# Order of the gate products, and the moment at which x is split again, in a streaming encoder layer

**Profiler page.** The page is one execution under the profiler, slowest core; times in us unless marked ns, Lnnn a source line. Parts: engine busy times, 40 slices in busy tenths (PEclk is TensorE's granted clock), DMA queues, the critical chain, the costliest instruction groups (busy, mean ns, idle before and its releaser), DMA issues. The chain is left out here.

```text
span 1680.4 us, 46726 instructions
## 1 busy us (share of the span) xinstructions
PE 1596.8 (95%) x20178; PEld 1301.9 (77%) x20178; DVE 829.2 (49%) x1156; ACT 879.6 (52%) x1834; POOL 516.1 (31%) x366
## 2 busy tenths in 40 slices
PE   6999999999999999999979999999999998899999
PEld 5788888888887888899957777777777776677787
DVE  5345444444444511122245776776776676544432
ACT  6466666666665511222355776677677575224420
POOL 3423121221220032212233654664565463400000
PEclk9999999999999999999999999999999998999999
DMA  6322111212113723433351232232223224276652
GB/s 240 104 61 91 71 59 51 67 55 71 54 53 120 246 83 119 153 113 89 118 195 54 75 99 67 75 91 75 75 80 86 61 92 164 95 292 227 215 177 76
DMA packets 136301, 184.43 MB, mean 110 GB/s; under 512 B 59153, under 2 KB 88337, under 8 KB 135842
## 3 DMA queue, kind: packets, MB, share of 16 engines
q1 hardware_dynamic: 129186, 170.83, 31.8%
q10 hardware_dynamic: 6912, 10.62, 1.8%
HBM read 122.42 MB, written 59.55 MB: 108 GB/s over the span
## 5 line engine op out<-in xcount | busy, mean ns | idle before, releaser
L677 PE MATMUL a_ps_proj<-a_w_hi,a_x_hi 128*128 128x512 f32 x384 | 156.8, 408 | 0.0
L677 PE MATMUL a_ps_proj<-a_w_hi,a_x_lo 128*128 128x512 f32 x384 | 151.1, 394 | 0.0
L677 PE MATMUL a_ps_proj<-a_w_lo,a_x_hi 128*128 128x512 f32 x384 | 150.5, 392 | 0.0
L587 DVE SCALAR_TENSOR_TENSOR a_stage<-a_ps_s,a_new_bias 128x256 f32<-128x256 f32 x64 | 27.2, 424 | 235.4 <-PE a_ps_s L704 235.4
L2446 PE MATMUL r_ps_gate<-gate_w_hi,gate_x_hi 128*128 128x512 f32 x272 | 120.4, 443 | 7.3 <-PEq L66 3.4
L1181 DVE SCALAR_TENSOR_TENSOR j_out<-j_ps,j_rest,j_part 128x512 f32<-128x512 f32 (+2 forms) x45 | 29.0, 644 | 170.4 <-ACT j_last_cols L1125 127.7
L2446 PE MATMUL r_ps_gate<-gate_w_lo,gate_x_hi 128*128 128x512 f32 x272 | 112.9, 415 | 0.0
L362 POOL TENSOR_TENSOR a_xT<-a_xT,a_row 128x1024 f32<-128x1024 f32 x17 | 40.3, 2372 | 234.4 <-DMA a_row<-scratch_rstd 225.4
L470 ACT ACTIVATE a_stage<-a_stage,a_small 128x640 f32<-128x640 f32 (+4 forms) x128 | 95.8, 752 | 1.2 <-DVE a_small L595 1.2
L1055 POOL TENSOR_TENSOR j_v_prev<-j_v_prev,shift_x 128x512 f32<-128x512 f32 x17 | 22.8, 1339 | 228.0 <-DMA j_v_prev<-scratch_v_raw 215.1
L704 PEld LDWEIGHTS a_ps_s<-a_kT,a_qT 64*128 64x128 f32 x592 | 60.2, 187 | 33.4 <-issue 28.3
(11 more groups left out here) (409 smaller groups left out, 4736.0 us busy)
## 6 DMA issues: line engine op xcount, KB each, us to landing
a_xT<-in_x_T SPq DMA_DIRECT2D x17, 512.0 KB, 3.3
scratch_xT<-a_xT SPq DMA_DIRECT2D x17, 512.0 KB, 2.6
raw<-scratch_xT SPq DMA_DIRECT2D x17, 512.0 KB, 5.6
scratch_gates<-r_gate_out SPq DMA_DIRECT2D x34, 256.0 KB, 3.0
z_gate<-scratch_gates SPq DMA_DIRECT2D x17, 512.0 KB, 3.8
a_x<-in_x_prompt SPq DMA_DIRECT2D x16, 512.0 KB, 3.3
o_x<-in_x_prompt SPq DMA_DIRECT2D x14, 512.0 KB, 4.5
out_y_prompt<-o_y SPq DMA_DIRECT2D x14, 512.0 KB, 2.9
```

The lines of the kernel that those rows point to most:

```text
L587: nc.vector.scalar_tensor_tensor(out=out[:, :, OLD:WIN], in0=ps_new, scalar=SCALE, in1=new_bias[:, 2 * c:2 * c + 2, :], op0=ALU.mult, op1= ...
L677: mm = nc.tensor.matmul(ps_proj[:], a[n % 2][:, k, :], w[:, k, g * AW:(g + 1) * AW], start=(k == 0 and i == 0), stop=(k == KT - 1 and i == 2))
```

**Timings so far.**

| | before |
|---|---|
| median of 3 runs | 1674.86 us (1671.25 to 1682.24) |
| profiled execution, its own time | 1682.24 us |
| its span | 1680.4 us |
| busy TensorE matmul | 1596.8 us (95%) |
| busy VectorE | 829.2 us (49%) |
| busy ScalarE | 879.6 us (52%) |
| busy GpSimd | 516.1 us (31%) |
| granted TensorE clock, mean | 0.984 |

**Computes.**

```python
proj = rms_norm(h_p, norm_gain[l]) @ w_in[l]           # (1, 2048, 1024) @ (1024, ...)
att, rcols, g_r = split_projection(proj)
q, k, v, g_a = attn_qkv(att, q_norm_gain[l], k_norm_gain[l])
o_a = chunk_band_attention(q, k, v, rel_pos_bias[l])
o_r, S_p = rwkv_branch(rcols, prev, S0, g_r, *rw)       # ends in y * silu(g_r)
z = concatenate([o_a * silu(g_a), o_r], axis=-1)
h_p = h_p + z @ w_out[l]
```

**Patch.** The three products of a block k are now made one after the other, where before all 16 products with x_hi came first and the 8 with x_lo last. The first product of each output waits for the first half of x_lo, and the thirteenth for the second half. ScalarE rounds the next x after the second gate copy (place 32.6) and waits for the last gate product of the tile before; it did so at place 26 and waited for the last product with x_hi, by a semaphore of its own, which is gone. The first gate copy moves from place 11.3 to 12.4 in ScalarE's order, behind `y_mat` and `y_cross` of the third solver level. GpSimd and VectorE no longer wait for the last gate product themselves before they write x_lo.

```diff
--- before.py
+++ after.py
@@ -1395,7 +1395,7 @@
             "y_sum", "y_centred", "y_sq", "y_var", "y_log", "y_rstd", "y_scaled", "y_gained", "y_based",
             "v_bonus", "out", "ps_y")}
         w_written, w_ready, q_written, z_ready, y_ready = sem("w_written"), sem("w_ready"), sem("q_written"), sem("z_ready"), sem("y_ready")
-        y_crossed, x_hi_read = sem("y_crossed"), sem("x_hi_read")
+        y_crossed = sem("y_crossed")
         rhs_written, rhs_ready, u_written, u_ready = sem("rhs_written"), sem("rhs_ready"), sem("u_written"), sem("u_ready")
         s_written, s_added, state_ready, o_stored = sem("s_written"), sem("s_added"), sem("state_ready"), shared.o_stored
         go_loaded, x_half_loaded, y_stored = sems2("go_loaded"), sems2("x_half_loaded"), shared.y_stored
@@ -1770,7 +1770,6 @@
 
             def split_x(t):
 
-                wait(pool, gate_written, 2 * t)
                 for i in range(2):
                     ks = slice(4 * i, 4 * i + 4)
                     pool.wait_ge(x_hi_ready, 2 * t + i + 1)
@@ -1898,7 +1897,7 @@
             def split_x(t):
 
                 act.wait_ge(gate_x_loaded[t % 2], 16 * (t // 2 + 1))
-                wait(act, x_hi_read, t)
+                wait(act, gate_written, 2 * t)
                 for i in range(2):
                     ks = slice(4 * i, 4 * i + 4)
                     nc.scalar.activation(x_hi[:, ks, :], x_raw[t % 2][:, ks, :], ACT.Copy).then_inc(x_hi_ready, 1)
@@ -1911,13 +1910,12 @@
                 nc.scalar.activation(gate_out[j][:], ps_gate[:], ACT.Copy).then_inc(gate_copied, 1)
 
             def gates(t, u, mode):
-                yield 11.3
-                copy_gates(t, 0)
+                for j in range(2):
+                    yield (12.4, 32.5)[j]
+                    copy_gates(t, j)
                 if t < DEC:
-                    yield 26
+                    yield 32.6
                     split_x(t + 1)
-                yield 32.5
-                copy_gates(t, 1)
 
             def first_gates(t, u, mode):
                 for i in range(4, 8 if t == 0 else 4):
@@ -2145,7 +2143,6 @@
                 if t == 1:
                     yield 31.6
                     dve.wait_ge(x_hi_ready, 4)
-                    dve.wait_ge(gate_written, 2)
                     nc.vector.tensor_tensor(x_lo[:], x_raw[1][:], x_hi[:].bitcast(F32), ALU.subtract).then_inc(x_lo_ready, 2)
 
             def add_x(n, j):
@@ -2433,19 +2430,16 @@
             def gate_products(t, j, first, n):
 
                 for i in range(first, first + n):
-                    k, m = divmod(i, 2) if i < 2 * KT else (i - 2 * KT, 2)
+                    k, m = divmod(i, 3)
                     if i == 0:
+                        pe.wait_ge(x_lo_ready, 2 * t + 1)
                         wait(pe, gate_copied, 2 * t + j)
-                    if m == 0 and k % 4 == 0:
-                        pe.wait_ge(x_hi_ready, 2 * t + k // 4 + 1)
-                    if m == 2 and k % 4 == 0:
-                        pe.wait_ge(x_lo_ready, 2 * t + k // 4 + 1)
+                    if i == 12:
+                        pe.wait_ge(x_lo_ready, 2 * t + 2)
                     if t == 0 and m == 0 and k % 2 == 0:
                         pe.wait_ge(w_lo_ready, 4 * j + k // 2 + 1)
                     x, w = ((x_hi, w_hi), (x_hi, w_lo), (x_lo, w_hi))[m]
                     mm = nc.tensor.matmul(ps_gate[:], x[:, k, :], w[:, j, k, :], start=i == 0, stop=i == 3 * KT - 1)
-                    if j == 1 and i == 2 * KT - 1:
-                        mm.then_inc(x_hi_read, 1)
                 if first + n == 3 * KT:
                     mm.then_inc(gate_written, 1)
```

**Predicted.** The prediction took TensorE, executing in order, to set the pace in the recurrent stage. About 1.0 us lost at each of 15 borders made 15 us, taken as 14, giving 1689 us, range 1677 to 1703.

**Outcome.** The kernel now needs 0.77% more time.

The changed kernel takes 1687.57 us (median of 11 runs, 1683.95 to 1692.11) against 1674.86 us (11 runs, 1670.4 to 1682.24). The ratio is 1.0077, 95% interval 1.0058 to 1.0095: slower by 12.7 us. The profiled execution took 1691.05 us, with a span of 1689.2 us and a granted TensorE clock of 0.989.

What follows compares the result with a forecast made beforehand.

Steps and rivals of the forecast that it cites:

- TensorE would stand for 1.45 us at each of 15 borders: At a tile's first gate product: TensorE arrives at 1020.79 us, x_lo comes at about 1022.3, a wait of 1.45 us.
- 0.8 us of each would stay on the solver's chain: At each tile border: 0.65 us of idle time ahead of solver step L2330 absorbs part of TensorE's wait, 0.8 us stay.
- the later first copy would make a stall of 0.7 us: First gate copy behind y_mat and y_cross: TensorE stalls 0.7 us; 0.52 us of idle time absorbs all but 0.2.
- The sum, 14 us, 1689 us: Over 15 tile borders: about 1.0 us each, 15 us, taken as 14 for what other waits absorb; 1689 us forecast.
- The step that missed is the one on GpSimd: At the tile border: GpSimd's 2.52 us subtraction starts later too; half of it, 1.26 us, counted in the path to x_lo.
- the 0.65 us of idle time for w_mat: At the tile border, after the first five gate products: TensorE waits 0.65 us for w_mat, taking up part of its stall.
- The move of the rounding: ScalarE's rounding of the next x moves from 1012.25 us to behind the second gate copy at 1019.71; x_hi at about 1020.9.

**Why the prediction was right, and which step of it missed.**

The main cause of the loss is that the first gate product of each tile now waits for x_lo, which is made from x_hi, which is now rounded only after the last gate product of the tile before and the copy of its output. TensorE executes in order, so the solver step behind that product comes late too. With only output 0's products put back in the old order, so that x_lo is needed 16 products later, the kernel took 1675.85 us, 0.9990 of the time before, where the change made 1.0077 of it: 14.6 us, more than the loss of 12.7.

It takes both, the early need and the late rounding. A kernel with the early need in output 0 and the early rounding was not run. Before the change the subtraction began at 1018.82 us at one border; its first half, 1.26 us, would have been over by 1020.1, and the first gate product began at 1020.79, so by this estimate the early need would have cost nothing there. But output 1, once it is interleaved, reads x_hi up to its 23rd product of 24, and with one buffer that pushes the rounding behind it.

- That TensorE would stand for 1.45 us at each of 15 borders, by adding up copy, rounding and half a subtraction, was right: 21.6 us in 15 waits, 1.44 us each. (Its own terms, 1022.3 less 1020.79, give 1.5. And x_lo was needed 16 products later before the change, at the 17th, not 17 later.)
- That 0.8 us of each would stay on the solver's chain was right: on undisturbed tiles (short ones, at full granted clock) the first `y_mat`, ScalarE's copy of a solver level, comes 5.52 us behind `z_cross`, its copy at the start of the border, and not 4.68, and with the first copy in its old place that delay is still 0.83 us three levels later (16.98 against 16.15 us).
- That the later first copy would make a stall of 0.7 us of which 0.2 stay, 3 us in all, was right for the stall (11.6 us in 15 waits, 0.77 each). Its price is small but not fixed: moved alone in the kernel before, the copy left the time at 0.9999 (0.9980 to 1.0017); a tile of the changed kernel is 0.35 us shorter with the copy in its old place (31.95 against 32.30 us), while that kernel took 1.0097 of the time before (1.0070 to 1.0124), no better than 1.0077, in runs at a slightly lower granted clock (0.983 to 0.987 against 0.985 to 0.991). With output 0 in its old order, the later copy cost 2.9 us (1675.85 against 1672.95 us), which is the size forecast, but the intervals of the two overlap. What of the 0.3 us in a tile reaches the time stays open.
- The sum, 14 us, 1689 us, came out at 12.7 us, 1687.57 us.
- The step that missed is the one on GpSimd: "GpSimd's subtraction ... starts later too" was counted as nothing but a part of the delay. It was in VectorE's way. Before, it ran into VectorE's multiplication of the state, which then took 1.32 us for 0.425, 15 times, ahead of w_mat. Held back alone in the kernel before, the subtraction gave 10 us (1665.80 against 1675.83 us, ratio 0.9942). In the changed kernel that gain is hidden: at one border w_mat starts at 1023.08 us, and TensorE comes to it only at 1025.50, behind the gate products that waited for x_lo. So the miss left the sum right.
- For the same reason the 0.65 us of idle time for w_mat, which "takes part of that up", was not free room. It was this collision's price, to be had back by one wait on GpSimd. For the net time it did not matter what had made it, and to subtract it was right; the estimate of what the early need of x_lo costs by itself would have been too low (21.6 us, or 19.0 us over 14 whole tiles of their traces, between the two kernels that differ in output 0's order and have the first copy in its old place, and not 0.8 times 15, 12 us; 14.6 us with the copy in its new place).
- The move of the rounding was priced by the x_lo that it delays, not by what ScalarE has to do after it. Moved alone it made the time 0.9995 of before although the collision was gone: rounding, activation-table load, Ln and Exp then stand back to back ahead of `y_mat`, which comes 5.11 us behind `z_cross` and not 3.96. In time it gives back nearly all that the late subtraction gains (9.3 of 10 us). In the changed kernel this is hidden too, since there `y_mat` waits for TensorE and comes at 5.52 us.

At the border, then, the slowest of three ways decides, counted from `z_cross` to `y_mat`: 4.68 us with the collision, 5.11 with the rounding ahead of Ln and Exp, 5.52 with the wait for x_lo, and 3.96 with none of them.

In sum, of a tile's 31.2 us on an undisturbed stretch, with the edits made in this order: the late subtraction takes off about 1.0 (31.13 to 30.10 us for the shortest tile), the late rounding adds 0.6 (30.74), the early need of x_lo adds 1.3 (31.95 with the first copy in its old place, 30.68 without the early need), and the later first copy 0.3 (32.30). Not all of this reaches the time: 15 times 1.03 us would be 15 us for the held subtraction, and 10 were measured; the kernel with the rounding moved has a shortest tile 0.39 us below that of before, 6 us in 15, and its time shows 0.7. Where the longer tiles lose it stays open. That the interleaved order of the products is as good as the old one for TensorE is shown by the tiles (30.68 us with output 1 interleaved, 30.74 in the old order), and its busy time, 30.0 us in a tile before and after.

**What to carry to other kernels.**

Before the order of a sum is changed, ask which operand comes last and where in the order it is first needed: with one buffer for each part, the operand that is made last, here by ScalarE and then GpSimd, belongs at the end of the sum, and an in-order engine passes its wait on to all that stands behind. An idle time ahead of the critical step is not yet slack: find out what made it, here a VectorE instruction three times its normal length, before it is counted as room for something else. A minimum and a maximum that differ by a factor of three for the same shape are worth a look at what the neighbouring engine did at that moment; here one more wait on GpSimd, which kept the two apart, was worth 10 us of 1676.

**What the runs showed of the hardware that was not expected.**

A 128x256 VectorE multiplication with both inputs in SBUF took 0.425 us alone and 1.32 us when it began 0.2 us into the second half of a GpSimd subtraction of 128x1024 elements; an addition (0.42 us, 128x256) and a product (0.68 us, 128x512) with one operand in PSUM were not touched by such a subtraction. GpSimd's own subtraction took 2.52 us with the collision and 2.52 to 2.54 us without.
